# Two transpose banks and earlier gates in an SSD scan, early copies of eight weight blocks, and a fourth weight slot for the last tile

**Trace summary.** One profiled execution on the slowest core, in us unless ns is written; L12 is line 12 of the kernel. 1 busy time (PEld: TensorE's weight loads), 2 busy tenths in 40 slices (PEclk: granted clock), 3 DMA queues, 4 the chain that ended last, 5 costly groups with the idle time before them and its releaser, 6 DMA issues.

```text
span 4814.4 us, 78472 instructions; the slowest of 8 cores (4755.8 to 4814.4 us)
## 1 busy us (share of the span) xinstructions
PE 3900.2 (81%) x26427; PEld 2225.8 (46%) x26427; DVE 2470.2 (51%) x4188; ACT 2312.4 (48%) x3639; POOL 840.2 (17%) x969
## 2 busy tenths in 40 slices
PE   5776778789987987779887998789987987789755
PEld 2433635346543734337443645346533734337333
DVE  3453525556555734457465646555545735446233
ACT  4461426734575434734465346734574434734242
POOL 1021400213012200123003210212012200122111
PEclk9888999899998998989998999899989998987756
DMA  9829983024411352023421353034412343023646
GB/s 204 167 53 168 202 220 125 11 99 167 154 57 64 135 185 102 35 90 135 178 92 52 127 188 118 10 108 162 152 54 67 138 179 106 31 81 113 159 161 242
DMA packets 184267, 588.58 MB, mean 122 GB/s; under 512 B 27878, under 2 KB 112094, under 8 KB 128147
## 3 DMA queue, kind: packets, MB, share of 16 engines
q0 software_dynamic: 135760, 463.15, 33.2%
q1 hardware_dynamic: 48121, 120.42, 6.9%
HBM read 557.80 MB, written 81.47 MB: 133 GB/s over the span
## 4 chain that ended last, share of the span: by engine, by line
PE 60%; ACT 12%; DMA 11%; issue 8%; DVE 7%; ACTq 0%; DVEq 0%; POOL 0%; SPq 0%; POOLq 0%
PE PS L485 19%; PE PS L399 18%; PE PS L392 12%; PE PS L725 4%; ACT R L947 3%; DMA wsl<-wscr 3%; DMA wsl<-w_in 3%; DMA wscr<-wsl 1%; DMA wsl<-w_up 1%; ACT R L1013 1%; DVE R L1293 1%; PE PS L611 1%; DVE SCR L1183 1%; PE PS L548 1%; PE PS L625 1%
## 5 line engine op out<-in xcount | busy, mean ns | idle before, releaser
L485 PE MATMUL PS<-hTw,wsl 128*128 128x258 bf16 (+1 forms) x9216 | 1100.3, 282 | 64.5 <-DMA wsl<-w_up 23.9
L485 PEld LDWEIGHTS PS<-hTw,wsl 128*128 128x128 bf16 x9216 | 917.7, 100 | 249.6 <-issue 79.1
L1358 DVE SCALAR_TENSOR_TENSOR SCR<-PS,cst_sb,SCR 128x512 f32<-128x512 f32 (+1 forms) x864 | 592.5, 693 | 148.8 <-ACT SCR L1064 101.0
L399 PE MATMUL PS<-wsl,hTw 128*128 128x512 bf16 (+2 forms) x2376 | 545.4, 381 | 122.3 <-DVE SCR L1378 29.7
L392 PE MATMUL PS<-hTw,wsl 128*128 128x512 bf16 (+1 forms) x2304 | 571.3, 398 | 17.2 <-DMA wsl<-w_in 8.8
L1451 POOL DMA_DIRECT2D wsl<-wscr x400 | 219.8, 550 | 2018.5 <-PE PS L399 1078.0
L1183 DVE SCALAR_TENSOR_TENSOR SCR<-PS,cst_sb,SCR 128x512 f32<-128x512 f32 (+1 forms) x648 | 443.3, 693 | 170.4 <-ACT SCR L903 123.8
L1064 ACT ACTIVATE SCR<-PS,cst_sb 128x512 f32<-128x512 f32 (+1 forms) x432 | 315.7, 733 | 382.9 <-PE PS L485 360.4
L845 ACT ACTIVATE SCR<-xt 128x1024 bf16<-128x1024 f32 (+1 forms) x66 | 69.8, 1057 | 848.9 <-DVE xt L1337 497.6
L399 PEld LDWEIGHTS PS<-wsl,hTw 128*128 128x128 bf16 (+1 forms) x2376 | 220.6, 102 | 376.3 <-issue 193.6
L399 PE MATMUL PS<-wsl,R 128*128 128x512 bf16 (+1 forms) x1584 | 357.9, 389 | 20.1 <-DMA wsl<-w_down 11.9
(11 more groups left out here) (177 smaller groups left out, 5268.6 us busy)
## 6 DMA issues: line engine op xcount, KB each, us to landing
wsl<-wscr POOLq DMA_DIRECT2D x384, 1024.0 KB, 5.9
wscr<-wsl SPq DMA_DIRECT2D x48, 1024.0 KB, 9.3
wsl<-w_in POOLq DMA_DIRECT2D x20, 1024.0 KB, 18.1
R<-xp SPq DMA_DIRECT2D x32, 512.0 KB, 7.8
xt<-xp SPq DMA_DIRECT2D x32, 512.0 KB, 12.4
yp<-xt SPq DMA_DIRECT2D x32, 512.0 KB, 3.4
wsl<-w_up POOLq DMA_DIRECT2D x24, 512.0 KB, 13.9
wsl<-w_down POOLq DMA_DIRECT2D x6, 1024.0 KB, 18.9
```

What stands on the lines that cost most here:

```text
L399: ins = pe.matmul(out, lhsT=src[:, koff + kc, b * 128: b * 128 + bs], rhs=slot[:, kc, 0:ncols], start=(start and kc == 0), stop=(stop and ...
L485: ins = pe.matmul(cv2(pair)[:, half, 0:255 + width], lhsT=slot[:, kc, c * 128:(c + 1) * 128], rhs=hTw[:, kc, t0:t0 + 255 + width], start=( ...
L1358: dve.scalar_tensor_tensor(out=acc, in0=cv_in(T, u % 4, tap), scalar=C('fw', ch * 3 + tap), in1=acc, op0=ALU.mult, op1=ALU.add).then_inc(* ...
```

**Timings so far.**

- time, median of 3 runs (lowest, highest): 4785.47 us (4777.08 to 5172.65)
- profiled execution: its own time, span: 4816.16 us, 4814.4 us
- spans of the 8 cores: 4755.8 to 4814.4 us
- busy share: TensorE, VectorE, ScalarE, GpSimd: 81%, 51%, 48%, 17%
- granted TensorE clock, mean of the profiled core: 0.893
- chain that ended last: TensorE, ScalarE, DMA, issue, VectorE: 60%, 12%, 11%, 8%, 7%
- DMA share, 120 to 240, 240 to 360, 360 to 480, 480 to 600 us: 0.88, 0.20, 0.96, 1.11
- granted clock in the sample, 4560 to 4814 us: 0.53 to 0.68

**Computes.**

```python
D_MODEL, SEQ, CHUNK, D_INNER, D_FF = 1024, 2048, 64, 2048, 3072
def layer(x, pe, kv_cache, ssm_ctx, h0, ffn_ctx, prm):
    proj = rmsnorm(x, g_mix) @ w_in                      # 1024 x 10272
    q, k, v, z, xbc, dt_raw, gates = jnp.split(proj, split_at, axis=-1)
    ya = band_attention(q, k, v, rel_bias)               # cached_attention for the sample
    xbc_c = jax.nn.silu(causal_dwconv(xbc_ext, conv_ssm_w, conv_ssm_b))
    xs, bm, cm = jnp.split(xbc_c, [D_INNER, D_INNER + N_GROUPS * D_STATE], axis=-1)
    y, h_fin = ssd(xs, dt, a_log, bm, cm, h0)            # chunked scan, 4 groups of 8 heads
    y = y + d_skip[:, None] * xs
    yb = rmsnorm(y * jax.nn.silu(z), g_ssm)
    gate_a, gate_b = jnp.split(jax.nn.sigmoid(gates + b_gate), 2, axis=-1)
    x = x + (gate_a * (ya @ w_proj_a) + gate_b * (yb @ w_proj_b)) @ w_out
    u = rmsnorm(x, g_ffn) @ w_up                         # 1024 x 6144
    ug, uv = jnp.split(causal_dwconv(u_ext, ffn_conv_w, ffn_conv_b), 2, axis=-1)
    x = x + (jax.nn.gelu(ug, approximate=True) * uv) @ w_down
    return x + jax.nn.sigmoid(rmsnorm(x, g_ple) @ w_ple_gate) * (pe @ w_ple), states
```

**Change tried.** Scan: the transposes of x alternate between banks 3 and 4, those of y between banks 4 and 3 (all blocks but the last), and the gates of a prompt tile use bank 2 alone. Each unit's gate stands ahead of that unit's `ssd_cb`, `ssd_x` and `ssd_yT` on TensorE and ScalarE. VectorE builds the diagonal of the norm (`ssd_dg`) in a block's third unit ahead of `ssd_y`, where it stood in the second unit behind `ssd_y`. ScalarE's `ssd_x` and `gate` and VectorE's `ssd_yb` read the new banks, and ScalarE's loop moves the gate as TensorE's does.

First tile: GpSimd issues 16 DMAs that cast the first eight w_up blocks from the input straight to the scratch; these blocks are then loaded from the scratch in the first tile too, and are not spilled.

Sample: half of R2 serves as a fourth slot, and loads run one block further ahead.

```diff
-        l_w = [sig("l_w%d" % i, 1, 16) for i in range(NSLOT)]
+        l_w = [sig("l_w%d" % i, 1, 16) for i in range(NSLOT + 1)]
+        o_cast = sig("o_cast", 16, 16)
...
+        def g_bank(T, c):
+
+            return 2 + (c % 2 if T.nb == 1 else 0)
+
+
+        wsl.append(R2[:, 4096:8192])
...
+        i_s = (NTILES - 1) * NPLAN if SAMPLE else NTILES * NPLAN
+        slot_of = [i % NSLOT if i < i_s else (3, i_s % 3, (i_s + 1) % 3, (i_s + 2) % 3)[(i - i_s) % 4] for i in range(NTILES * NPLAN)]
+
+        def w_prev(i):
+
+            return max((k for k in range(max(0, i - 8), i) if slot_of[k] == slot_of[i]), default=None)
+
+        def is_cast(j):
+
+            return W_U <= j < W_U + 8
+
+
+        n_loads, sums = [], [0] * 4
+        for i in range(NTILES * NPLAN):
+            sums[slot_of[i]] += len(plan[i]) if i < NPLAN and not is_cast(i) else 1
+            n_loads.append(sums[slot_of[i]])
 
         def w_loads(i):
-            return sum(len(plan[k]) if k < NPLAN else 1 for k in range(i % NSLOT, i + 1, NSLOT))
+            return n_loads[i]
+
+        def w_spills(j):
+
+            return sum(not is_cast(k) for k in range(j % NSLOT, j + 1, NSLOT))
...
             def ssd_cb(T, b):
                 t, nt, cb = T.t, T.bs, T.cols(b)
                 if b >= 3:
-                    pe.wait_ge(*d_yb.at(t, 4 * (b - 3) + 3))
+                    pe.wait_ge(*d_yb.at(t, 4 * (b - 3) + 2))
                 elif b > 0:
-                    pe.wait_ge(*a_xm.at(t, 3 * (b - 1) + 2))
+                    pe.wait_ge(*a_xm.at(t, 3 * (b - 1) + 1))
...
-                if k == 0:
+                if k == 1:
                     pe.wait_ge(*a_cb.at(t, b))
-                else:
-                    pe.wait_ge(*a_xm.at(t, 3 * b + k - 1))
+                elif k == 2:
+                    pe.wait_ge(*a_xm.at(t, 3 * b))
+                elif b >= 3:
+                    pe.wait_ge(*d_yb.at(t, 4 * (b - 3) + 3))
+                elif b > 0:
+                    pe.wait_ge(*a_xm.at(t, 3 * (b - 1) + 2))
                 ins = None
                 for i, c in enumerate(((16, 17, 18, 19, 0, 1, 2, 3), range(4, 12), range(12, 16))[k]):
-                    ins = pe.transpose(out=bankb(4)[0:nt, i * 128:(i + 1) * 128], in_=R1[:, c, cb], identity=identb)
+                    ins = pe.transpose(out=bankb((3, 4, 3)[k])[0:nt, i * 128:(i + 1) * 128], in_=R1[:, c, cb], identity=identb)
                 ins.then_inc(*p_xm.inc(t, 3 * b + k))
...
-                bk = 4 + k if b == nb - 1 else 4
+                bk = 4 + k if b == nb - 1 else 4 - k % 2
                 if k == 0:
                     pe.wait_ge(*d_dg.at(t, b))
-                    if b == nb - 1:
+                if b == nb - 1:
+                    if k == 0:
                         pe.wait_ge(*d_hs.at(t, 4 * nb - 1))
-                    elif b + 2 < nb:
-                        pe.wait_ge(*a_xm.at(t, 3 * (b + 2) + 2))
-                    else:
-                        pe.wait_ge(*d_yb.at(t, 4 * (b - 1) + 3))
-                elif b < nb - 1:
-                    pe.wait_ge(*d_yb.at(t, 4 * b + k - 1))
+                elif k >= 2:
+                    pe.wait_ge(*d_yb.at(t, 4 * b + k - 2))
+                elif b + 2 < nb:
+                    pe.wait_ge(*a_xm.at(t, 3 * (b + 2) + 1 + k))
+                else:
+                    pe.wait_ge(*d_yb.at(t, 4 * (b - 1) + 2 + k))
...
             def gate(T, c):
-                if c >= 2:
+                if T.nb > 1 and c >= 1:
+                    pe.wait_ge(*a_gt.at(T.t, c - 1))
+                elif c >= 2:
                     pe.wait_ge(*a_gt.at(T.t, c - 2))
-                mm_fm(bank(2 + c % 2)[:, 0:T.ncol], weights(T, W_G + c // 4), c % 4, hT, T.ncol).then_inc(*p_g.inc(T.t, c))
+                elif c == 1:
+                    pe.wait_ge(*a_xm.at(T.t, 2))
+                mm_fm(bank(g_bank(T, c))[:, 0:T.ncol], weights(T, W_G + c // 4), c % 4, hT, T.ncol).then_inc(*p_g.inc(T.t, c))
 
...
+                    for c in range(4 * u // nb, 4 * (u + 1) // nb):
+                        gate(T, c)
                     if g == 0 and b + 1 < nb:
                         ssd_cb(T, b + 1)
                         ssd_x(T, b + 1, 0)
                     if g >= 2 and b > 0:
                         ssd_yT(T, b - 1, 2 * g - 4)
                         ssd_yT(T, b - 1, 2 * g - 3)
-                    for c in range(4 * u // nb, 4 * (u + 1) // nb):
-                        gate(T, c)
...
+                    if g == 2 and b > 0:
+                        ssd_dg(T, b - 1)
                     ssd_y(T, u)
-                    if g == 1 and b > 0:
-                        ssd_dg(T, b - 1)
...
-                    (t, j), s = divmod(i, NPLAN), i % NSLOT
-                    if i >= NSLOT:
-                        pool.wait_ge(*last_use((i - NSLOT) // NPLAN, (i - NSLOT) % NPLAN))
-                        if i - NSLOT < NPLAN:
-                            pool.wait_ge(*o_w[s].at((i - NSLOT) // NSLOT))
-                    if t == 0:
+                    (t, j), s, k = divmod(i, NPLAN), slot_of[i], w_prev(i)
+                    if k is not None:
+                        pool.wait_ge(*last_use(k // NPLAN, k % NPLAN))
+                        if k < NPLAN and not is_cast(k):
+                            pool.wait_ge(*o_w[s].at(w_spills(k) - 1))
+                    elif s == NSLOT:
+                        pool.wait_ge(*p_pb.at(t - 1, 7))
+                    if t == 0 and not is_cast(j):
                         for (wap, r0, nk, c0, ncol, off) in parts(j):
                             pool.dma_start(out=wsl[s][:, off:off + nk * ncol].rearrange("p (k n) -> p k n", n=ncol),
                                            in_=wap[r0:r0 + nk * 128, c0:c0 + ncol].rearrange("(k p) n -> p k n", p=128)).then_inc(l_w[s].handle, 16)
                     else:
-                        if t == 1:
-                            pool.wait_ge(*o_w[j % NSLOT].at(j // NSLOT))
+                        if t == 0:
+                            pool.wait_ge(*o_cast.at(0, 2 * (j - W_U) + 1))
+                        elif t == 1 and not is_cast(j):
+                            pool.wait_ge(*o_w[j % NSLOT].at(w_spills(j) - 1))
                         pool.dma_start(out=wsl[s][:, 0:block_len(j)], in_=wscr[j, :, 0:block_len(j)]).then_inc(l_w[s].handle, 16)
+
+            def cast_weights():
+
+                n = 0
+                for j in range(W_U, W_U + 8):
+                    for (wap, r0, nk, c0, ncol, off) in parts(j):
+                        pool.dma_start(out=wscr[j, :, off:off + nk * ncol].rearrange("p (k n) -> p k n", n=ncol),
+                                       in_=wap[r0:r0 + nk * 128, c0:c0 + ncol].rearrange("(k p) n -> p k n", p=128)).then_inc(*o_cast.inc(0, n))
+                        n += 1
...
             for T in tiles:
+                ns = NSLOT + 1 if T.sample else NSLOT
                 if T.sample:
                     pool.wait_ge(*d_ya.at(T.t, 0, back=1))
                     pool.dma_start(out=kTb[1][:], in_=ckT).then_inc(*l_ck.inc(0))
                     for b in range(4):
                         pool.dma_start(out=vbh[1][:, b, :, 0:64], in_=cv[b * 128:(b + 1) * 128, :].rearrange("p (h d) -> p h d", d=64)).then_inc(*l_cv.inc(0, b))
-                load_weights(T, W_G + NSLOT)
+                load_weights(T, W_G + ns)
+                if T.t == 0:
+                    cast_weights()
...
-                load_weights(T, W_U + NSLOT)
+                load_weights(T, W_U + ns)
                 for c in range(24):
                     if c % 2 == 1:
-                        load_weights(T, W_U + NSLOT + c // 2 + 1)
+                        load_weights(T, W_U + ns + c // 2 + 1)
...
                 for j in range(j0, j1):
-                    s = j % NSLOT
-                    sp.wait_ge(l_w[s].handle, 16 * w_loads(j))
-                    sp.dma_start(out=wscr[j, :, 0:block_len(j)], in_=wsl[s][:, 0:block_len(j)]).then_inc(*o_w[s].inc(j // NSLOT))
+                    if not is_cast(j):
+                        s = j % NSLOT
+                        sp.wait_ge(l_w[s].handle, 16 * w_loads(j))
+                        sp.dma_start(out=wscr[j, :, 0:block_len(j)], in_=wsl[s][:, 0:block_len(j)]).then_inc(*o_w[s].inc(w_spills(j) - 1))
```

More of the change, by code:

```diff
@@ L404, in weights @@
                 i = T.t * NPLAN + j
-                pe.wait_ge(l_w[i % NSLOT].handle, 16 * w_loads(i))
-                return wsl[i % NSLOT][:, 0:4096 if j != W_DT else 256].rearrange("p (k n) -> p k n", n=512 if j != W_DT else 32)
+                pe.wait_ge(l_w[slot_of[i]].handle, 16 * w_loads(i))
+                return wsl[slot_of[i]][:, 0:4096 if j != W_DT else 256].rearrange("p (k n) -> p k n", n=512 if j != W_DT else 32)
             def rms_T(T, w, b):
@@ L971, in ssd_x @@
                 if k == 0:
-                    act.activation(out=bm_tm[b % 2][0:nt, :], in_=bankb(4)[0:nt, 0:512], func=AF.Copy)
```

(11 more changed lines are left out.)

**Estimate beforehand.** No engine was taken as full in the scan; TensorE, idling on one PSUM bank, was what the tile's end waits for. Scan 135, first tile 25 and sample 15 us gave 175 us off 4785: 4610 us, range 4540 to 4690 us.

**After the run.** Run time went down by 4.1%.

The changed kernel takes 4584.43 us (median of 4 runs, 4579.74 to 4624.64), a ratio of 0.9591 to the kernel before, 95% interval 0.956 to 0.9622.

The account below looks back on a forecast made before the run.

Parts of the forecast that it names:

- The main cause: Prompt tile's scan: TensorE idles as transposes of x and y share one PSUM bank; waits 255 us in all, mostly removable.
- the scan's term: Prompt tile's scan: a block goes from 30.5 to about 25 us, three times a tile, 135 us over eight tiles.
- ScalarE close behind: Scan block: ScalarE's 19 us are close behind TensorE, so not all of the waits can come back.
- The gates' place: Scan: the gate's matmuls, now ahead of the transposes, cover part of the remaining waits; no size of its own.
- The wait for the norm: Scan: the 44.2 us wait for the norm's diagonal hangs on ScalarE, whose order puts the gate ahead of it.
- The first tile: First tile's w_up wait, 23.9 us: early copies fit where DMA share was 0.20; 25 us saved, with spills that go away.
- strongest way to the other side: Copies in GpSimd's queue delay scan work and weight blocks some 120 us, ScalarE's order eats two thirds of scan's gain: 4845 us.
- The sample: Sample's weight loads: a fourth slot evens out waits of 18.9 and 14.1 us, saving 15 us.

**Why the prediction was right in its main point, and where it was wrong.**

The prediction said 4610 us, 4540 to 4690; 4584.43 us lies in the range. That is in part luck: the total hides a scan that was taken at well under its gain and a first tile with the wrong sign.

- **The main cause.** Right: the transposes of x and y went through one PSUM bank, and TensorE waited for each copy out of it, 210.7 us over the run. With the two banks alone the kernel took 4557.83 us, a ratio of 0.9541 (0.9522 to 0.9559); with the scan part of the change alone the ratio was 0.9551 (0.9524 to 0.9579), and with all of it 0.9591 (0.956 to 0.9622). So the second bank is the whole gain, and more.
- **The size of the scan's term, the step that failed by most.** The prediction took a block of the scan from 30.5 to 25 us and counted that three times a tile: 17 us a tile, 135 us in all. The block was right: the two middle blocks of the second tile became 5.8 us shorter each, where 5.5 us were forecast. The count was wrong: the last block became 4.1 us shorter too, and the first block with what stands ahead of it 12.3 us. That makes 28.0 us in this scan (117.9 to 89.9 us), 25.6 us a tile over six tiles, and with 2.4 us outside the scan 28.0 us a tile. Measured by itself the scan part took 214 us off. Of the 25.6 us, 21.2 are idle time that went; the other 4.4 are busy time at a higher clock (in the second tile 86.40 to 78.86 us, the granted clock 0.81 to 0.91), for which the sum had no term.
- **ScalarE close behind.** The prediction held that ScalarE, at 19 us of a block of 30.5 us, would keep part of the waits. No such cap shows: ScalarE's 70 us of work a tile fit into 90, and two banks for y alone brought 2.6%, both together 4.6%, about as much as the waits that went in each case.
- **The gates' place.** The prediction let it cover part of the waits. It brought nothing: 4558.95 and 4564.86 us with it, 4549.72 to 4562.02 us without. With one bank it did harm, 4816.5 against 4773.4 us in the median of four cores at the same clock overall, 0.9%, and covered no wait: TensorE's idle time in six scans was 190.0 us before and 189.9 us with the gates moved, while its busy time for the same matmuls grew from 504.5 to 554.2 us at a lower clock.
- **The wait for the norm.** Right that it would stay, 44.2 us before and 60.7 us after, but not for its reason, ScalarE's new order: with the banks alone and ScalarE's order as before it was 58.3 us.
- **The first tile, wrong in sign.** The prediction took 25 us off, since the DMA engines were at a share of 0.20 there and had room. They had room (0.81 there after); GpSimd could not issue the batch without a stop. It stood 85.7 us ahead of the last of 16 copies, until the other 15 had landed, and the scan's state work stood behind it. TensorE waited 40.2 us for that and 15.5 us for small rows behind the copies, against 11 us saved on w_up. Without the copies the kernel took 4530.90 and 4547.23 us. The prediction's strongest way to the other side, that the copies hold GpSimd's queue up and cost some 120 us, came true for some 45 of them.
- **The sample.** Forecast 15 us; the fourth slot is worth about 23 us (4530.90 and 4547.23 us with it, 4558.95 and 4564.86 us without, copies in neither). Waits for weights there fell from 48.1 to 27.9 us.

In sum the scan's 214 us, less about 45 for the copies, plus 23 for the slot, is 192 us off; a ratio of 0.9591 on some 4777 us is 195 us off. The forecast was 175 us, of which 135 for the scan. The errors in the scan and in the first tile had opposite signs.

The small rows' 15.5 us came although they are issued by SyncE and the copies by GpSimd. By the Trainium skill, "DMA: Bandwidth & Descriptors", section "Issuing engines are not separate DMA queues", DMAs of all issuing engines run on the same 16 DMA engines and interleave; the trace agrees, the store of these rows landing 10.1 us after its issue with the copies, 4.6 us in the kernel before and 5.0 us in the changed kernel without the copies.

**What to carry to other kernels.**

When an in-order engine waits for one PSUM bank to be copied out, count those waits one by one and try a second bank before reordering work around them; here moving work ahead of the waits brought nothing with two banks and cost time with one. Price such waits in full where the copying engine is busy less than the shortened span, add the clock's share, and count every part of the stage in which they stand, its start and its last block too.

Before putting a batch of DMAs on an engine that also computes, ask how many it can issue before it stands still, and what is queued behind it: free DMA engines don't show that.

**What the runs showed of the hardware.**

- GpSimd issued 15 copies of 512 KB each (from DRAM to DRAM, f32 to bf16, 0.9 us an issue) with pauses of 9 us at most, and stood ahead of the sixteenth until all 15 had landed: 85.7 us when they were issued in one batch and 37.9 us when two went out with each unit of the scan. On all eight cores of both profiles the sixteenth was issued 0.48 us after the last of the 15 had landed. Other sizes or counts weren't tried, so whether it is the number of copies or their bytes or pieces that stops GpSimd isn't shown.
- A short wait can cost twice. A gate's eight matmuls behind a wait of TensorE of 3.38 us took 3.49 us, as this timeline of before shows; the next gate, behind a wait of 0.94 us, took 1.89 us.

```profile
934.09 0.58 PE L668 MATMUL PS<-vb 128*128 128x128 bf16 x4 [3.38 <-DVE R L1293]
934.47 3.49 PE L392 MATMUL PS<-hTw,wsl 128*128 128x512 bf16 x8
...
941.52 1.89 PE L392 MATMUL PS<-hTw,wsl 128*128 128x512 bf16 x8
```

The granted clock in these two stretches (before the DMA's two numbers) is 0.54 and 1.00, near 1.2 and at 2.4 GHz, the two levels of the clock:

```profile
934.47:937.96 3.49, 3.49 (x11) 1.28 (x10) 1.89 (x3) 0.00 (x0) 0.58 (x1) 0.54 0.03 7
941.52:943.41 1.89, 1.89 (x12) 0.88 (x10) 1.63 (x3) 0.00 (x0) 0.69 (x1) 1.00 0.00 0
```

The Trainium skill, "TensorE: Matmul & The Clock Gate", section "What's actually happening", has a hardware block set this clock by how busy TensorE has been recently; the rows agree, with 0.54 behind the longer wait and 1.00 behind the shorter.
